# Rows of the last two experts added on chip by TensorE, and the read back rows added after the last eviction

### What is the reference?

```python
D_MODEL, SEQ, DEPTH, N_EXPERTS, TOP_K_INNER, D_EXPERT = 1024, 512, 2, 32, 2, 512

for l in range(DEPTH):
    ...
    x = x + gt1 * mix
    h2 = rms_norm(x, g_norm2[l]) * (1.0 + sc2) + sh2
    x = x + gt2 * hier_moe(h2, w_router_group[l], w_router_expert[l],
                           w_exp_gate[l], w_exp_up[l], w_exp_down[l])
return rms_norm(x, g_final)

# hier_moe: each token has two experts of one group, with a gate for each
def run(args):
    xe, e_i = args
    hdn = jax.nn.silu(xe @ w_gate[e_i]) * (xe @ w_up[e_i])
    return hdn @ w_down[e_i]
contrib = yb[dest].astype(F32) * sg[:, None]
jnp.zeros((T, d), F32).at[stok].add(contrib)
```

### What was edited?

The rows of experts 30 and 31 are no longer scattered and read back. They stay in the two tiles `yexp`, and TensorE multiplies them with two selection matrices (which row goes to which token, times the gate) into four PSUM banks; VectorE adds the result to `x`, two halves for each tile of tokens. The gates are computed before the slot lists, since expert 30's and 31's gates travel through the same list product as their token numbers. A token whose expert is 30 or 31 no longer has its row in the table; its gate for the read back is set to zero, and the table is filled with `x` first, so that all its rows are finite. The SyncE queue reads the table back once expert 29's rows are scattered and the buffers `work` and `home` are read by their last experts, ahead of the next layer's input weights. VectorE adds these rows after it has evicted expert 31's. The idle products in the gap go from 16 to 4. The parts left out below are semaphores, the view `over_y` (`arena[:, D:2 * D]`) and the branches for overflow.

```diff
@@ -289,6 +289,9 @@
         for b in range(7):
             at[(l, "exp", b)] = (b, used[b])
             used[b] += NE
+        for t in range(TT):
+            for h in range(2):
+                take((l, "last_rows", t, h), (0, 1, 2, 7)[2 * (t % 2) + h])
     return at
 
 
...
@@ -345,7 +349,12 @@
 
         lower = [probs[:, 2 * k:2 * k + 2, :].rearrange("p a s -> p (a s)") for k in range(2)] \
             + [probsT[:, :, :, :].rearrange("p a t q -> p (a t q)"), tmp[:, :, :].rearrange("p a s -> p (a s)")]
-        yrow = [(lower[t], xs[:, t, :]) for t in range(TT)]
+        upper = home[:, :, :].rearrange("p k n -> p (k n)").rearrange("p (t d) -> p t d", t=TT)
+        yrow = [(lower[t], upper[:, t, :]) for t in range(TT)]
+        select = z[:, :, HALO:HALO + S]
+        last_gate = sb("last_gate", [P, 2])
+        over_gates = sb("over_gates", [P, 2 * TT])
+        last_token = sb("last_token", [P, 2, TT])
         rT = sb("rT", [P, 2, P])
         next_sum = [arena[:, 5120:5632], arena[:, 5632:6144], arena[:, 6144:6656], work[:, NPROB * S:NPROB * S + S]]
         early_sum = [arena[:, 4096 + 512 * i:4096 + 512 * i + 512] for i in range(4)]
...
@@ -693,7 +706,7 @@
             for b in range(1, NBLK):
                 last = slot_values(b)
             link(last)
-            slot_of_rank().then_inc(slots_ready, 1)
+            link(slot_of_rank())
 
             dve.wait_ge(rexp_ready, 2 * (l + 1))
             link(dve.tensor_reduce(rt[:, pgrp:pgrp + TT], r3(diff), AX_X, ALU.add))
@@ -712,16 +725,32 @@
             link(last)
             for i in range(2):
                 link(dve.tensor_tensor(gates[:, i, :], parts[2 * i], parts[2 * i + 1], ALU.add))
+
+            ends, kept2 = slot_val[:, :, NE - 2:NE], rt[:, 36:36 + 2 * TT]
+            flat_gates = gates[:, :, :].rearrange("p k t -> p (k t)")
+            first_block = view(z, 356, [[W, P], [NBLK, 2 * TT]])
+            link(dve.tensor_tensor(kept2, flat_gates, first_block, ALU.mult))
+            link(dve.tensor_tensor(over_gates[:, :], flat_gates, kept2, ALU.subtract))
+            dve.tensor_tensor(ends, hot.rearrange("p k t e -> p (k t) e")[:, :, NE - 2:NE],
+                              view(z, 236, [[W, P], [1, 2 * TT], [0, 2]]), ALU.mult).then_inc(slots_ready, 1)
+            link(dve.tensor_scalar(flat_gates, rt[:, e01:e01 + 2 * TT], NE - 2.5, None, ALU.is_lt))
+            link(dve.tensor_tensor(flat_gates, flat_gates, kept2, ALU.mult))
+
             def rest():
 
                 for n in range(len(ADA_NEXT[l]) // 2):
                     mods_out(l + 1, n)
+                await_filled(dve, (l, "more_lists"))
+                link(dve.tensor_copy(last_gate[:, :], bank((l, "more_lists"))[:, NE - 2:NE]))
                 link(slot_lists((l, "more_lists"), NE, P))
                 dve.sem_inc(more_ready, 1)
+                for t in range(TT):
+                    last = dve.tensor_scalar(last_token[:, :, t], gidx[:, NE - 2:NE], -P * t, None, ALU.add)
+                link(last)
 
             return rest
 
-        def experts_dve(dve, l, rest):
+        def experts_dve(dve, link, l, rest):
             def at(b, e):
                 return e + expert_bank(l, b)
 
@@ -750,17 +779,33 @@
                 def body(w):
                     dve.wait_ge(filled[5], at(5, e) + 1)
                     if not isinstance(it, int) or it >= 1 or l:
-                        dve.wait_ge(yrow_out[j], 16 * it + 16 * l * HE)
+                        dve.wait_ge(yrow_out[j], 16 * it + 16 * l * (HE - 1))
                     dve.tensor_tensor(yexp[j][0:w, 0:512], ps[0:w, 5, :], gate[0:w, 1, 0:512], ALU.mult).then_inc(drained[5], 1)
                     dve.wait_ge(filled[6], at(6, e) + 1)
                     dve.tensor_tensor(yexp[j][0:w, 512:D], ps[P - w:P, 6, :], gate[0:w, 1, 512:D], ALU.mult).then_inc(drained[6], 1)
                 by_width(dve, words, it, j, body)
+
+            def last_selects():
+
+                for i in range(2):
+                    for t in range(TT):
+                        ins = dve.tensor_scalar(select[:, i, P * t:P * t + P], C["iota"], last_token[:, i, t:t + 1],
+                                                last_gate[:, i:i + 1], ALU.is_equal, ALU.mult)
+                ins.then_inc(select_ready, 1)
+
+            def add_rows(t):
+
+                dve.wait_ge(lower_in[t], 16 * (l + 1))
+                link(dve.scalar_tensor_tensor(x[:, t, :], yrow[t][0], gates[:, 0, t:t + 1], x[:, t, :], ALU.mult, ALU.add))
+                dve.wait_ge(yrow_in[t], 16 * (l + 1))
+                link(dve.scalar_tensor_tensor(x[:, t, :], yrow[t][1], gates[:, 1, t:t + 1], x[:, t, :], ALU.mult, ALU.add))
 
             expert_tokens(0, 0)
             words = wide_words(dve, l)
             rest()
             expert_hidden(0, 0, 0)
             expert_tokens(1, 1)
+            last_selects()
             expert_rows(0, 0, 0)
             expert_hidden(1, 0, 1)
             expert_tokens(2, 0)
@@ -777,6 +822,9 @@
             expert_hidden(NE - 1, HE - 1, 1)
             expert_rows(NE - 2, HE - 1, 0)
             expert_rows(NE - 1, HE - 1, 1)
+            for t in range(TT):
+                add_rows(t)
+            dve.sem_inc(rows_added, 1)
             with on_overflow(dve, l):
                 with dve.Fori(0, NE * (NBLK - 1)) as n:
                     dve.wait_ge(over_pe[l], 4 * n + 1)
...
@@ -827,23 +881,13 @@
                 load_ada(0, u)
                 if u == 1:
                     sp.dma_start(x[:, :, :], a["x"].rearrange("b (t p) d -> p (b t) d", p=P)).then_inc(x_in, 16)
-            def load_rows(l):
-
-                with on_overflow(sp, l):
-                    sp.wait_ge(over_out[l], 16 * NE * (NBLK - 1))
-                for j in range(2):
-                    sp.wait_ge(yrow_out[j], 16 * HE * (l + 1))
-                yv = yexp_d[l].rearrange("(k t p) d -> t k p d", k=2, p=P)
-                for t in range(0, TT, 2):
-                    sp.dma_start(yrow[t][1], yv[t, 1]).then_inc(yrow_in[t], 16)
+            def load_rows(l, k, t, landed):
+
+                sp.dma_start(yrow[t][k], yexp_d[l].rearrange("(k t p) d -> t k p d", k=2, p=P)[t, k]).then_inc(landed, 16)
 
             for l in range(DEPTH):
                 for n, (c0, w) in enumerate(WIN_COLS):
                     unit = UNIT["win", l, n]
-                    if l and n == 2:
-                        load_rows(l - 1)
-                        sp.wait_ge(yrow_in[TT - 2], 16 * l)
-                        sp.wait_ge(yrow_in[TT - 1], 16 * l)
                     if n == WIN_FIRST:
                         for m, u in ADA_EARLY[l]:
                             load_ada(m, u)
@@ -853,6 +897,8 @@
                 for n in range(2):
                     unit = UNIT["wout", l, n]
                     load(unit, slot(unit), a["w_out"][l].rearrange("(k p) n -> p k n", p=P)[:, :, 512 * n:512 * n + 512])
+                for k in range(2):
+                    sp.dma_start(yexp_d[l].rearrange("(k s) d -> k s d", k=2)[k], a["x"].rearrange("b s d -> (b s) d")).then_inc(fill_out, 16)
                 for m, u in ADA_NEXT[l]:
                     load_ada(m, u)
                 flat = [a[name][l].rearrange("e (p k) n -> e p (k n)", p=P) for name in ("w_exp_gate", "w_exp_up", "w_exp_down")]
@@ -875,6 +921,7 @@
                 def await_first_free(b):
 
                     if b == HOME and l:
+                        sp.wait_ge(x_done, TT * l)
                         await_expert_used(l - 1, *last_expert(l - 1, b))
                     if b < SLOTS:
                         await_ring_read(l, max(n for n in RING[l] if RING[l][n] == b))
@@ -926,6 +973,14 @@
                 for m in (0, 1, 3, 4, 2, 5):
                     expert_unit(NE // TURN, m)
 
+                for j in range(2):
+                    sp.wait_ge(yrow_out[j], 16 * (HE - 1) * (l + 1))
+                await_expert_used(l, *last_expert(l, WORK))
+                await_expert_used(l, *last_expert(l, HOME))
+                for t in range(TT):
+                    load_rows(l, 0, t, lower_in[t])
+                    load_rows(l, 1, t, yrow_in[t])
+
                 with on_overflow(sp, l):
                     sp.wait_ge(filled[6], expert_bank(l, 6) + NE)
                     sp.wait_ge(filled[1], expert_bank(l, 1) + NE)
...
@@ -1027,14 +1086,14 @@
 
                 for e in range(2):
                     gather(e)
-                for e in range(NE):
-                    if e + 2 < NE:
-                        gather(e + 2)
+                pool.wait_ge(fill_out, 32 * (l + 1))
+                for e in range(NE - 2):
+                    gather(e + 2)
                     scatter(e)
                 pool.wait_ge(more_ready, l + 1)
                 with on_overflow(pool, l):
                     for j in range(2):
-                        pool.wait_ge(yrow_out[j], 16 * HE * (l + 1))
+                        pool.wait_ge(yrow_out[j], 16 * (HE - 1) * (l + 1))
```

(61 more changed lines are left out.)

### What did one profiled run look like?

One profiled execution on the slowest core, in us unless ns is written; L12 is line 12 of the kernel. 1 busy time (PEld: TensorE's weight loads), 2 busy tenths in 40 slices (PEclk: granted clock), 3 DMA queues, 4 the chain that ended last, 5 costly groups with the idle time before them and its releaser, 6 DMA issues.

```text
span 1784.6 us, 22330 instructions
## 1 busy us (share of the span) xinstructions
PE 1584.0 (89%) x7460; PEld 765.9 (43%) x7460; DVE 715.8 (40%) x1461; ACT 435.2 (24%) x995; POOL 160.1 (9%) x184
## 2 busy tenths in 40 slices
PE   5999999998998998878889999999899989887783
PEld 2455655463333343333345555455433333333331
DVE  1577476662222212212257855743422222212224
ACT  2111467112121111111121016741111112111111
POOL 0000000111111011111000000001110111111010
PEclk9999999989999999999999999999999999999997
DMA  9625633479999999999972355213899999999995
GB/s 361 237 71 189 212 116 106 152 311 360 405 398 403 407 405 399 411 409 415 371 273 95 135 195 210 69 48 122 321 400 404 402 412 401 408 413 403 396 409 191
DMA packets 124293, 528.44 MB, mean 296 GB/s; under 512 B 17184, under 2 KB 23328, under 8 KB 77568
## 3 DMA queue, kind: packets, MB, share of 16 engines
q1 hardware_dynamic: 106704, 491.46, 70.3%
q0 software_dynamic: 12480, 24.51, 4.3%
q10 hardware_dynamic: 4976, 10.55, 1.7%
HBM read 520.96 MB, written 23.86 MB: 305 GB/s over the span
## 4 chain that ended last, share of the span: by engine, by line
PE 68%; DMA 14%; ACT 5%; DVE 5%; SPq 4%; issue 4%; ACTq 0%; DVEq 0%; POOLq 0%
PE ps L1424 28%; PE ps L1058 18%; DMA ring<-in_w_exp_up 10%; PE ps L1271 6%; PE ps L1422 4%; PE ps L1213 2%; ACT arena L1701 2%; PE ps L1227 2%; SPq L873 2%; SPq L863 2%; PE ps L1253 2%; ACT arena L1715 1%; DMA ring<-in_w_in 1%; PE ps L1084 1%; PE ps L1397 1%
## 5 line engine op out<-in xcount | busy, mean ns | idle before, releaser
L1424 PE MATMUL ps<-ring,arena 128*64 128x512 f32 x1728 | 490.6, 609 | 53.5 <-ACT arena L1715 29.9
L1424 PEld LDWEIGHTS ps<-ring,arena 128*64 128x64 f32 x1728 | 157.9, 140 | 282.4 <-issue 266.5
L1058 PE MATMUL ps<-ring,hT 128*128 128x512 f32 (+1 forms) x768 | 254.3, 486 | 1.4 <-DVE z L1868 0.9
L746 DVE TENSOR_TENSOR arena<-ps,arena 64x512 f32<-64x512 f32 (+1 forms) x64 | 44.3, 693 | 459.4 <-ACT arena L1709 380.9
L1709 ACT ACTIVATE arena<-ps 128x512 f32<-128x512 f32 x64 | 38.2, 597 | 756.3 <-PE ps L1424 705.5
L1058 PEld LDWEIGHTS ps<-ring,hT 128*128 128x128 f32 x768 | 144.0, 190 | 100.9 <-issue 90.7
L754 DVE TENSOR_TENSOR arena<-ps,gate 64x512 f32<-64x512 f32 (+1 forms) x64 | 43.7, 683 | 280.2 <-PE ps L1424 260.2
L1023 POOL DMA_INDIRECT yexp_d<-arena,masks x64 | 59.7, 932 | 836.2 <-DVE arena L756 774.0
L1424 PE MATMUL ps<-home,arena 128*64 128x512 f32 x304 | 115.6, 601 | 11.2 <-ACT arena L1715 5.1
L1424 PE MATMUL ps<-hT,arena 128*64 128x512 f32 x272 | 104.6, 602 | 9.7 <-DMA work<-in_w_exp_up 4.9
L1424 PE MATMUL ps<-work,arena 128*64 128x512 f32 x288 | 106.7, 595 | 7.1 <-ACT arena L1715 5.1
(11 more groups left out here) (233 smaller groups left out, 1735.7 us busy)
## 6 DMA issues: line engine op xcount, KB each, us to landing
ring<-in_w_exp_up SPq DMA_DIRECT2D x80, 1024.0 KB, 23.7
ring<-in_w_exp_down SPq DMA_DIRECT2D x78, 1024.0 KB, 24.4
ring<-in_w_exp_gate SPq DMA_DIRECT2D x74, 1024.0 KB, 24.2
ring<-in_w_ada SPq DMA_DIRECT2D x24, 2048.0 KB, 10.4
ring<-in_w_in SPq DMA_DIRECT2D x8, 2048.0 KB, 21.5
home<-in_w_exp_gate SPq DMA_DIRECT2D x14, 1024.0 KB, 27.3
home<-in_w_exp_up SPq DMA_DIRECT2D x12, 1024.0 KB, 28.4
hT<-in_w_exp_down SPq DMA_DIRECT2D x12, 1024.0 KB, 24.1
```

The source lines that it names most:

```text
L1058: last = pe.matmul(out, lhs(k), rhs(k), start=(k == 0), stop=(k == n - 1))
L1424: last = [pe.matmul(outs[c][HALF * c:HALF * c + HALF, :], lhs(k)[:, 0:HALF], rhs(c, k), start=(k == 0), stop=(k == n - 1), tile_position=( ...
```

### What were the times without the change?

| what | value |
|---|---|
| time, median of 3 runs | 1784.95 us (1782.51 to 1791.69) |
| the profiled execution's own time | 1786.48 us |
| its span in the trace | 1784.6 us |
| mean granted TensorE clock | 0.971 of full |
| busy: TensorE, VectorE, ScalarE, GpSimd | 1584.0, 715.8, 435.2, 160.1 us |
| DMA, mean over the span | 296 GB/s |
| chain that ended last | TensorE 68%, DMA 14%, ScalarE 5%, VectorE 5% |

### What happened to the run time?

The edit cost 0.68% of the run time.

| | kernel before | kernel after |
|---|---|---|
| median time | 1785.88 us (1782.51 to 1791.69, 8 runs) | 1798.41 us (1794.13 to 1803.79, 8 runs) |
| ratio after to before | | 1.0068, 95% interval 1.0048 to 1.0087 |
| profiled execution: time, span | 1786.48, 1784.6 us | 1798.32, 1796.3 us |

What follows compares the result with a forecast made beforehand. The prediction took the chain where a layer's experts end as what the change acts on: boundary -3.3, end -1.1, routing +2.6, sum -1.8 us, giving about 1783 us, range 1775 to 1790.

Steps and rivals of the forecast that it cites:

- Of that I give back about 1: Layer boundary: about 1 us of the 4.3 lost, as TensorE finishes added products before transposing, after a possible clock drop.
- +1.3 us in each layer, +2.6 together, perhaps partly absorbed while weights stream: Routing: second slot-list signal moves behind the gates and three small operations, to about 1270.9 from 1268.2, delaying TensorE's list products.
- 4.3 earlier: Layer boundary: first tile of x complete at about 897.7 instead of about 902.0, without last scatter and read back.
- the terms add up to 11.8: Eviction's end to first finished tile: eight adds, 10.4 us, plus two PSUM adds of about 0.7 each, 1.4.
- the 3.3 that I had for it: Layer boundary: net gain of 3.3 us, after giving back about 1 of the 4.3.
- -1.1: End of the program: net gain of 1.1 us, from 1.7 gained to the first tile less later tiles' losses.
- 1.7 sooner: End of the program: eviction's end to first tile takes 11.8 us instead of 13.6, counted as -1.7.
- where I had 0.6: End of the program: three later tiles lose about 0.2 us each, two PSUM adds replacing one add of 1.2.
- The way to slower that I named: Boundary: row loads delay themselves and next layer's input weights, first products at half clock; some 10 us, about 1796; slower 0.07.
- The fills of the table: Mixing: two fills of 4 MB cost nothing, since slices 4 to 7 show 106 to 237 GB/s.

### Why was the prediction wrong?

The prediction was 1783 us, a gain of 2 us, with a range up to 1790; the kernel took 1798.41 against 1785.88, a ratio of 1.0068.

**The main cause.** TensorE's added products wait for PSUM banks that VectorE, by the order of its program, empties late. The sum of the last two experts' rows is sixteen float32 products, 13.97 us in one piece. They were given four PSUM banks, so the second eight must wait until VectorE has emptied the first, and VectorE does so only after eight adds of rows read back, 10.5 us, all placed behind the last eviction. So where the first layer ends TensorE stood still for 4.90 us, the second eight began 12.3 us after the eviction's end and took 9.90 us, and the second layer began 28.15 us after the eviction instead of 22.93. With eight banks in place of four, and the idle products held until the first tile of `x` is finished, this boundary fell to 20.55 us, and the ratio to 1.0038. The second cause is of like size: the signal for the slot lists now comes after the gates. That part alone, put into the kernel before, cost a ratio of 1.0048, 8.6 us. With both causes taken away (eight banks, and a fourth idle product in the pause that the later signal leaves) 1.0020 was left, with an interval of 1.0010 to 1.0030, clear of the 1.0048 to 1.0087 of the changed kernel.

**The step that failed most: "Of that I give back about 1" for TensorE's added products at the boundary.** The prediction gave neither their length nor their banks. The length could be read from the kernel before: sixteen idle products of the same shape take 14.00 us, so 0.875 us each; the profile lists 32 records for them, two for each float32 product. The Trainium skill, "FP8 and Floating Point Precision", section "TensorE Precision Notes", says that true float32 takes four passes through the array; by that and 2.4 GHz an estimate is 4 x 512 / 2.4 = 853 ns for one product, and the trace's 875 ns agrees. The length alone would have fitted the 1 us: in one piece the products ended 14.2 us after the eviction, 1.2 us behind the first finished tile. The banks did not. They stood in the diff, four numbers indexed by `t % 2`. Their price was 7.6 us at the boundary (28.15 against 20.55 with eight banks), 2.8 of it clock: with the pause filled by five idle products the second eight products began as late as before but took 7.13 us in place of 9.90, and the boundary was 25.39 us. The Trainium skill, "PSUM — Partial Sum Buffer", section "Specifications (TRN2)", states eight banks for each partition; the run with eight agrees, each of the eight sums had a bank of its own and none of the sixteen products waited for VectorE.

**The idle products at the boundary.** These are products whose results nobody reads. The prediction has no term for them: the change has four where sixteen were. Sixteen had stood in a gap, where they held nothing up; the four stand behind late sums, on the path, and without them the boundary was 3.3 us shorter (24.83 against 28.15).

**Routing: "+1.3 us in each layer, +2.6 together, perhaps partly absorbed while weights stream".** The step is that the list product waits longer for its signal. The size of the signal's delay was right: I had it 5.5 us after VectorE begins the second slot matrices, and there it came, with the list product starting at 5.6 us. Where the clock stayed at 2.4 GHz the cost was 1.1 us in the second layer and 1.55 in the first, so that part holds. What I left out is the clock. TensorE stands still before the signal, and where the pause was 2.1 to 2.35 us, in four routings, the product took 3.5 to 3.7 us in place of 2.0. The first routing cost 3.17 us in the profiled execution of the changed kernel. Of the 8.6 us that the later signal costs alone, 5.2 went when one more idle product filled the pause. The granted clock was 0.53 over the slow product and 1.00 over the fast one. The Trainium skill, "TensorE: Matmul & The Clock Gate", section "What's actually happening", says "the default state is throttled, and activity releases the throttle"; the traces agree. None of the delay was absorbed by the weights' stream: the expert stages were no shorter for starting later (481.26 and 481.34 us in the first layer).

**The boundary's gain: the first tile of `x` complete "4.3 earlier".** Its size was too large by 1.1 us, and it was read from one execution. From the eviction's end to the first finished tile I had 11.9 us (the terms add up to 11.8), and it took 13.0, the difference being the pause at the branch for overflow, 1.0 us. In the kernel before it took 16.2 us, and 14.4 and 16.5 us in two other executions of the same code. Once the banks no longer stood in the way the boundary was 2.4 us shorter than the 22.93 of before, against the 3.3 that I had for it, but 0.5 to 2.6 us shorter over all three executions of the old code. So leaving out the last scatter and the read back is a gain, of somewhat less than I thought.

**The end of the program: "-1.1".** It came out at +1.35 us. The last eight products ran from 1780.36 to 1789.2, and VectorE's last tile waited for them, but that is the smaller part: with eight banks the end was only 0.5 us shorter, still 0.85 us slower than before. There the first tile was finished 13.0 us after the eviction, 0.6 us sooner than the 13.6 of before, where I had 1.7 sooner: the pause at the branch again. From the first tile to the last it took 8.35 us against 7.06, 1.3 more, where I had 0.6: each tile's two adds from PSUM take 1.52 us, with a wait of 0.24 behind them, for one add of 1.28.

**The way to slower that I named**, row loads and input weights arriving late, did not happen; that its figure, about 1796, lies near the measured 1798.41 is chance. VectorE's eight adds ran back to back from 889.09 us, with no wait for a load, with eight banks the second layer began 20.55 us after the eviction with the same loads, and its first products ran at the full clock (eight in 7.11 us). The fills of the table cost nothing that can be seen, as I had it: the first layer up to its routing took 396.13 us against 396.00, and the second layer's mixing stage 356.99 against 356.71. I put the traffic in slices 4 to 7 at 106 to 237 GB/s; the page shows 106 to 212 there, which changes nothing.

**What stays open.** With both causes gone 3.6 us are left, of which the ends and the routings account for 1.2 in the profiled execution. The rest lies in the long stretches, which vary by 2.6 to 4.2 us between single executions, so it can't be assigned. Also open is why the timed gains were smaller than those in the traces' short stretches: 5.4 us of 8.1 with eight banks, about 1.4 of 3.3 without the idle products at the boundary, and none of about 3 with the pause filled there. The last two were timed in 4 runs each. No run moved VectorE's adds from PSUM ahead of its adds of rows read back, which might take the same wait away.

### What carries over to other kernels?

When work moves from DMA to TensorE, write down for each added product its length, from a row of the same shape and type, and which buffer it fills and who empties that buffer, at what place in its own program: here the gain from a shorter chain was real, and a wait for banks behind 10.5 us of adds was larger. A signal that came 2.8 us later let its reader start 1.4 us later and cost 3 to 4 us where the reader's clock fell in the pause; fill the pause to the length it now has, and take filler out where it has moved onto the path. Before taking a gain from one profile, look how much the same stretch varies: the boundary of the old code took 21.07, 22.93 and 23.19 us in three.

### What did the runs show of the hardware?

The pause in which TensorE's granted clock holds and the one in which it falls lie close together in these eight profiled executions. In routing, after the change of the signal, pauses of 0.2 to 1.4 us were followed by a list product of 2.0 us, and pauses of 2.1 to 2.35 us by one of 3.5 to 3.7 us, with nearly the same instructions around both. Which of the two came up differed between executions of nearly the same code, and between the two layers of one execution. So one profile can show little more than half of such a cost: the two routings cost 4.3 us together in the profiled execution of the changed kernel, and 7.6 in that of the kernel with the late signal alone.
